# Two-layer hybrid decoder trunk: projections of neighbouring chunks interleaved, and new durations for the build-time scheduler

## The edit

The projections of a chunk become functions, one for each weight tile, and a list `order` says in which order they run. Until now chunk g ran to its last merge gate before chunk g+1 began. Now, from merge tile m1 on, one tile of the next chunk's first five (akv, aq, rk, rq, rv) follows each merge tile: m0, m1, akv', m2, aq', m3, rk', m4, rq', m5, rv', m6, m7, and then the middle tiles (ag', rg', cc', cx', cg', cb'). The loader of `ringA` follows the same list. One more `c4` buffer is given, one fewer `y` (two stay) and one fewer `f` (eleven stay). The scheduler's durations are replaced: a projection's product of eight 512-column matmuls goes from 1.86 to 1.73 us, one of eight 128-column matmuls from 0.78 to 0.43, some DVE, ACT and POOL operations are changed as shown, and a PE result counts as there 0.2 us after the modelled end of its last matmul. The computation and the number of instructions for it stay the same.

```diff
 LAT = 0.12
-PE_SLACK = 0.6
+PE_SLACK = 0.7
+PE_DRAIN = 0.2
 DMA_RATE = 240e3
 DMA_LAT = 2.2
...
-                x = d.end + (lat if (d.eng != eng or d.dma is not None) else (0.0 if eng == "pe" else 0.06))
+                x = d.end + (lat if (d.eng != eng or d.dma is not None) else (0.0 if eng == "pe" else 0.11))
...
+                if eng == "pe":
+                    end += PE_DRAIN
...
-    return 0.17 + n * 0.00082 + 0.08 * ptr
+    return 0.17 + n * 0.00082 + 0.12 * ptr
...
-    return k * max(0.098, n / 2230.0 + 0.003)
+    return k * max(0.04, n / 2370.0)
...
-        c4 = pool(8, [128, 4, CW], BF16, "c4")
+        c4 = pool(9, [128, 4, CW], BF16, "c4")
...
-        y_p = pool(3, [128, 512], BF16, "y")
+        y_p = pool(2, [128, 512], BF16, "y")
...
-        f_p = pool(12, [128, 512], F32, "f")
+        f_p = pool(11, [128, 512], F32, "f")
...
         def loader(ring, names):
-            for gi, grp in enumerate(groups):
+            for gi, nm in names:
+                grp = groups[gi]
...
-                    op0=ALU.mult, op1=ALU.mult), 1100, [xs[j].b, st.b, gpre.b], [hh.b])
+                    op0=ALU.mult, op1=ALU.mult), 1250, [xs[j].b, st.b, gpre.b], [hh.b])
...
-                                                                  scalar2=None, op0=ALU.mult), t_pool(n) * 0.6)],
+                                                                  scalar2=None, op0=ALU.mult), t_pool(n) * 1.22)],
...
-                                                       in1=t0.t[:, 0:n], op0=ALU.mult, op1=ALU.add), n, [uu.b, t0.b, wcv.b], [t0.b])
+                                                       in1=t0.t[:, 0:n], op0=ALU.mult, op1=ALU.add), n + 60, [uu.b, t0.b, wcv.b], [t0.b])
...
-        def proj_flow():
-            for gi, grp in enumerate(groups):
...
+        def tile_rot(gi, grp, nm):
+            slot, wv = yield from w_take(gi, nm)
+            for c in grp:
+                if not c.full and nm == "rq":
+                    continue
+                dst = yield Alloc(c4m if c.meta else c4)
+                if nm == "rk":
+                    c.krT = dst
+                else:
+                    c.qrT = dst
+                for h in range(4):
+                    (ps,) = yield proj(c, slot, wv, h * 128)
+                    W.spawn(ev_rot(c, h, ps, dst, c.rk_ok if nm == "rk" else c.rq_ok), 1, "ev_rot")
+            W.put(slot)
...
+        def tile_m(gi, grp, d):
+            slot, wv = yield from w_take(gi, "m%d" % d)
+            for c in grp:
+                if c.full:
+                    for i, g in enumerate(G_ORDER):
+                        (ps,) = yield proj(c, slot, wv, i * 128)
+                        W.spawn(ev_tm(c, d, g, ps), 1, "ev_tm")
+                if d == 7:
                     W.put(c.hT)
+            W.put(slot)
+
+
+        HEAD = ["akv", "aq", "rk", "rq", "rv"]
+        MID = ["ag", "rg", "cc", "cx", "cg", "cb"]
+        order = [(0, nm) for nm in HEAD]
+        for gi in range(len(groups)):
+            order += [(gi, nm) for nm in MID]
+            nxt = [(gi + 1, nm) for nm in HEAD] if gi + 1 < len(groups) else []
+            for d in range(8):
+                order.append((gi, "m%d" % d))
+                if d >= 1 and nxt:
+                    order.append(nxt.pop(0))
+
+        def proj_flow():
+            for gi, nm in order:
+                grp = groups[gi]
+                if nm == "akv":
+                    yield from tile_akv(gi, grp)
+                elif nm == "aq":
+                    yield from tile_aq(gi, grp)
+                elif nm in ("rk", "rq"):
+                    yield from tile_rot(gi, grp, nm)
+                elif nm == "rv":
+                    yield from tile_rv(gi, grp)
+                elif nm in ("ag", "rg", "cg"):
+                    yield from tile_gate(gi, grp, nm)
+                elif nm == "cc":
+                    yield from tile_conv(gi, grp)
+                elif nm == "cb":
+                    yield from tile_cb(gi, grp)
+                elif nm != "cx":
+                    yield from tile_m(gi, grp, int(nm[1:]))
...
-            yield dve(lambda e: e.tensor_tensor(out=dst, in0=src, in1=dst, op=ALU.mult), 4 * r, [ps.b, c.sag.b], [c.sag.b])
+            yield dve(lambda e: e.tensor_tensor(out=dst, in0=src, in1=dst, op=ALU.mult), 2 * r, [ps.b, c.sag.b], [c.sag.b])
...
-                        op0=ALU.mult, op1=ALU.mult), 512, [z.b, sq.b, gpost.b], [z.b])
+                        op0=ALU.mult, op1=ALU.mult), 620, [z.b, sq.b, gpost.b], [z.b])
...
-        W.spawn(loader(ringA, namesA), 1, "loadA")
-        W.spawn(loader(ringB, namesB), 2, "loadB")
+        W.spawn(loader(ringA, order), 1, "loadA")
+        W.spawn(loader(ringB, [(gi, nm) for gi in range(len(groups)) for nm in namesB]), 2, "loadB")
```

More of the change, by code:

```diff
@@ new lines, in loader @@
+                if l:
+                    yield cast_ok[(l, nm)]
+                kc, n, off = plan[nm]
+                sz = kc * n
+                slot = yield Alloc(ring)
+                dst = slot.t[:, 0:sz]
+                if first:
+                    src = bass.AP(wp_h, l * total + off, [[sz, 128], [1, sz]])
+                    yield Req([("pool", lambda e: e.dma_start(out=dst, in_=src), 0.0)], [], [slot.b], dma=slot.sems[0],
+                              nbytes=sz * 256)
+                    bb = wb_b.setdefault((l, nm), Buf("wb"))
+                    bsrc = bass.AP(wb_h, l * total + off, [[sz, 128], [1, sz]])
+                    box = w_tok(gi, nm)
+                    box[1] = slot
+                    yield Req([("sp", lambda e: e.dma_start(out=bsrc, in_=dst), 0.0)], [slot.b], [bb], dma=slot.sems[2],
+                              nbytes=sz * 256)
+                    W.hit(box[0])
+                else:
+                    bsrc = bass.AP(wb_h, l * total + off, [[sz, 128], [1, sz]])
+                    yield Req([("sp", lambda e: e.dma_start(out=dst, in_=bsrc), 0.0)], [wb_b[(l, nm)]], [slot.b],
+                              dma=slot.sems[1], nbytes=sz * 256)
+                    box = w_tok(gi, nm)
+                    box[1] = slot
+                    W.hit(box[0])
@@ L1114, in load_rot @@
             W.hit(c.rot_ok)
-        def proj_flow():
-            for gi, grp in enumerate(groups):
[L1118 to L1197, removed]
-                        W.spawn(ev_cc(c, ct, ps), 1, "ev_cc")
-                        (ps,) = yield proj(c, wcx, vcx, ct * 128)
-                        W.spawn(ev_cx(c, ct, ps), 1, "ev_cx")
-                W.put(wcc, wcx)
-                slot, wv = yield from w_take(gi, "cg")
-                for c in grp:
-                    if not c.full:
-                        continue
-                    c.cga = yield Alloc(c4m if c.meta else c4)
@@ new lines, in tile_akv @@
+        def tile_akv(gi, grp):
+            for c in grp:
+                yield c.hT_ok
+                c.carried = Tok()
+                c.cc_ok = [Tok() for _ in range(4)]
+                c.ccs = {}
+                c.halo_ok = Tok()
+                c.u_ok = Tok(4)
+                c.cg_ok = Tok(4)
+                c.gc_ok = [Tok() for _ in range(4)]
+                if not c.meta:
+                    W.spawn(carry(c), 1, "carry")
+                else:
+                    W.hit(c.carried)
+            slot, wv = yield from w_take(gi, "akv")
+            for c in grp:
+                (ps,) = yield proj(c, slot, wv, 0)
+                W.spawn(ev_k(c, ps), 1, "ev_k")
+                (ps,) = yield Req([("pe", lambda e, ps, c=c: [proj_tok(c, slot, wv, b, 128, 128, b * 128, ps)(e)
+                                                               for b in range(c.nb)][-1], t_mm(8 * c.nb, 128))],
+                                  [slot.b, c.hT.b], pools=(PS,), slack=0.15)
+                W.spawn(ev_v(c, ps), 1, "ev_v")
+            W.put(slot)
@@ L1207, in proj_flow, with tile_aq @@
+        def tile_aq(gi, grp):
+            slot, wv = yield from w_take(gi, "aq")
+            for c in grp:
+                if c.full:
+                    c.qT = yield Alloc(c4m if c.meta else c4)
                     for ct in range(4):
                         (ps,) = yield proj(c, slot, wv, ct * 128)
-                        W.spawn(ev_gate(c, ct, ps, c.cga, c.cg_ok), 1, "ev_gate")
-                W.put(slot)
-                slot, wv = yield from w_take(gi, "cb")
-                for c in grp:
-                    if not c.full:
-                        continue
-                    for ct in range(4):
-                        (ps,) = yield proj(c, slot, wv, ct * 128)
-                        W.spawn(ev_cb(c, ct, ps), 1, "ev_cb")
@@ L1218, in proj_flow @@
-                W.put(slot)
-                for d in range(8):
-                    slot, wv = yield from w_take(gi, "m%d" % d)
-                    for c in grp:
-                        if not c.full:
-                            continue
-                        for i, g in enumerate(G_ORDER):
```

(83 more changed lines are left out.)

## The program it belongs to

```python
D_MODEL, BATCH, SEQ, DEPTH, N_META, BLOCK = 1024, 16, 2048, 2, 16, 128
def hybrid_layer(x, valid, pos, rel_bias, g_pre, w_in, conv_w, sinks, w_branch, w_out, g_post):
    h = rms_norm(x, g_pre)
    proj = h @ w_in                                                  # (B, Lp, 8448)
    (aq, ak, av, ag, rq, rk, rv, rg, cb, cc, cx, cg, merge) = jnp.split(proj, _split_points(), axis=-1)
    ya = sliding_window_attention(aq, ak, av, sinks, rel_bias, valid) * jax.nn.silu(ag)  # window 128, 8 heads of 64
    yr = retention(rq, rk, rv, valid, pos) * jax.nn.silu(rg)         # rotated q and k, chunk by chunk, a running state
    yc = short_conv_mixer(cb, cc, cx, conv_w, valid) * jax.nn.silu(cg)
    branches = jnp.stack([ya, yr, yc], axis=2)                       # (B, Lp, 3, 512)
    branch_out = jnp.einsum('blgc,gcd->blgd', branches, w_branch)    # (B, Lp, 3, D)
    gates = jax.nn.sigmoid(merge.reshape(B, Lp, N_BRANCH, D_MODEL))
    mixed = jnp.sum(gates * branch_out, axis=2) @ w_out
    return x + rms_norm(mixed, g_post).astype(x.dtype)
# 16 meta tokens lead every sequence; the layer runs DEPTH times
```

## The kernel as it stood

| | |
|---|---|
| time, median of 3 runs (lowest) | 3220.09 us (3214.76) |
| profiled execution, its own time | 3218.84 us |
| its span on the slowest core | 3217.3 us (other cores from 3193.9) |
| PE busy | 2817.3 us (88%) |
| VectorE (DVE) busy | 2064.5 us (64%) |
| ScalarE (ACT) busy | 1153.0 us (36%) |
| GpSimd (POOL) busy | 802.3 us (25%) |
| granted PE clock over the span | 0.966 |

### Its profile

One profiled execution on the slowest core, in us unless ns is written; L12 is line 12 of the kernel. 1 busy time (PEld: TensorE's weight loads), 2 busy tenths in 40 slices (PEclk: granted clock), 3 DMA queues, 4 the chain that ended last, 5 costly groups with the idle time before them and its releaser, 6 DMA issues.

```text
span 3217.3 us, 57036 instructions; the slowest of 8 cores (3193.9 to 3217.3 us)
## 1 busy us (share of the span) xinstructions
PE 2817.3 (88%) x17032; PEld 1370.7 (43%) x17032; DVE 2064.5 (64%) x5086; ACT 1153.0 (36%) x2268; POOL 802.3 (25%) x749
## 2 busy tenths in 40 slices
PE   2887798898998989899898998989899898989996
PEld 1443343443444444444444444444444444444443
DVE  2852764847659394775938568494956759395573
ACT  2422333414343342434334243442424343242332
POOL 1132222231222323121232213223222222312222
PEclk9998899999999999999999999999999999999998
DMA  8769678577653543535354353544435353543533
GB/s 192 180 133 222 173 156 223 162 182 211 161 183 144 189 146 131 207 109 194 135 184 158 105 198 117 197 142 167 165 123 199 119 196 135 178 158 120 192 110 118
DMA packets 98644, 523.88 MB, mean 163 GB/s; under 512 B 11728, under 2 KB 13776, under 8 KB 71448
## 3 DMA queue, kind: packets, MB, share of 16 engines
q1 hardware_dynamic: 92448, 474.80, 43.2%
q0 software_dynamic: 4928, 45.12, 9.2%
q10 hardware_dynamic: 968, 0.31, 0.1%
HBM read 509.13 MB, written 80.30 MB: 183 GB/s over the span
## 4 chain that ended last, share of the span: by engine, by line
PE 56%; DVE 15%; issue 11%; DMA 9%; ACT 5%; POOL 2%; SPq 1%; DVEq 0%; ACTq 0%; POOLq 0%
PE ps L69 54%; DVE f L84 5%; ACT p L75 3%; DMA x<-x 3%; DMA ringA<-w_bf 2%; PE ps L72 2%; DVE f L90 2%; DVE sm L84 2%; DMA ringA<-w_packed 1%; POOL f L87 1%; DVE y L87 1%; DVE x L84 1%; DMA wcv<-conv_w 1%; SPq L111 1%; DMA x<-xs 1%
## 5 line engine op out<-in xcount | busy, mean ns | idle before, releaser
L69 PE MATMUL ps<-hT,ringA 128*128 128x512 bf16 x7808 | 1826.1, 387 | 110.3 <-DVE f L84 52.2
L69 PEld LDWEIGHTS ps<-hT,ringA 128*128 128x128 bf16 x7808 | 754.4, 99 | 1026.0 <-issue 217.0
L90 DVE SCALAR_TENSOR_TENSOR f<-tm,ps 128x512 f32<-128x512 bf16 (+1 forms) x408 | 267.1, 657 | 723.9 <-PE ps L69 714.9
L75 ACT ACTIVATE tm<-ps 128x512 bf16<-128x512 f32 (+1 forms) x408 | 233.2, 573 | 890.0 <-PE ps L69 889.7
L84 POOL TENSOR_TENSOR c<-f 128x512 bf16<-128x512 f32 x256 | 334.7, 1307 | 630.0 <-DVE f L84 403.0
L69 PE MATMUL ps<-c,ringB 128*128 128x512 bf16 x1536 | 361.6, 379 | 1.8 <-POOL c L84 1.6
L75 ACT ACTIVATE f<-ps 128x512 f32<-128x512 f32 (+1 forms) x204 | 116.7, 573 | 517.6 <-PE ps L69 285.6
L75 ACT ACTIVATE p<-ssb,sm 128x256 bf16<-128x256 f32 (+2 forms) x520 | 250.4, 497 | 79.9 <-DVE sm L90 51.5
L84 POOL TENSOR_TENSOR f<-f 128x512 f32<-128x512 f32 (+1 forms) x136 | 164.0, 1206 | 428.2 <-DVE f L90 428.2
L84 DVE TENSOR_TENSOR f<-ps,rot 64x512 f32<-64x512 f32 (+1 forms) x384 | 264.6, 689 | 9.7
L69 PE MATMUL ps<-ringB,c 128*128 128x512 bf16 x1024 | 235.6, 385 | 12.4 <-POOL c L84 8.6
(11 more groups left out here) (124 smaller groups left out, 2557.6 us busy)
## 6 DMA issues: line engine op xcount, KB each, us to landing
ringA<-w_bf SPq DMA_DIRECT2D x150, 1024.0 KB, 6.0
ringA<-w_bf SPq DMA_DIRECT2D x120, 768.0 KB, 4.7
ringB<-w_bf SPq DMA_DIRECT2D x60, 768.0 KB, 5.8
x<-x SPq DMA_DIRECT2D x64, 512.0 KB, 8.5
x<-xs SPq DMA_DIRECT2D x64, 512.0 KB, 6.5
ringB<-w_bf SPq DMA_DIRECT2D x30, 1024.0 KB, 7.0
xs<-x SPq DMA_DIRECT2D x32, 512.0 KB, 3.0
out<-x SPq DMA_DIRECT2D x32, 512.0 KB, 3.0
```

What stands on the lines that cost most here:

```text
L69: self.calls.append(lambda e: e.matmul(*a, **k))
L75: self.calls.append(lambda e: e.activation(*a, **k))
L90: self.calls.append(lambda e: e.scalar_tensor_tensor(*a, **k))
```

## A guess before measuring

The prediction took PE to bound the kernel, its idle time being what could be won. Its sum was 3220 - 100 (half of 200 us idle) - 10 (start and tail) = 3110 us, range 3040 to 3185.

## Measured

Faster: a run takes 7.3% less time than it did.

| | before | after |
|---|---|---|
| time, median | 3220.09 us | 2983.01 us |
| ratio after to before, 95% interval | | 0.9267 [0.9241, 0.9294] |
| profiled execution, its span | 3217.3 us | 2977.4 us |
| PE busy (share) | 2817.3 us (88%) | 2751.1 us (92%) |
| DVE busy (share) | 2064.5 us (64%) | 2040.3 us (69%) |

The account below looks back on a forecast made before the run.

Parts of the forecast that it names:

- The mechanism: Key and query rotation fills DVE (19.4 of 20 us) while PE waits; moving next-chunk work beside merge gates uses DVE's room.
- about half of the 200 us to go: Between first chunks and tail, about half of PE's 200 us idle time was expected to go: 100 us.
- start and tail: Outside the steady windows, start and tail were to gain some 10 us at most.
- the missing y buffer: Attention's last two blocks, with two y buffers, wait for gate ag after the merge; no separate size given.
- a greedy order's other waits: In the new order, a greedy order leaves waits of other kinds; no separate size given.
- The time that could be won: PE's idle time: about 33 us in 400, or 200 us over roughly 2400 us between first chunks and tail.
- the clock had little left to give: In three steady 400 us windows PE's granted clock was already 0.99 to 1.00.
- The feared way to the other side: Attention holds both y buffers until ag, stalling branch products: 13 us for each of 15 chunks, about 3310 us; chance 0.10 slower.

## Review

### Why the prediction had the way right and half the size

**Main cause.** The kernel fell from 3220 to 2983 us because PE has work of another chunk while DVE is full, and because the order in which the instructions are placed was built with durations near those that PE shows in the trace. PE's idle time in the stretch from 600 us to 107 us before the end fell from 221 to 50 us. Both parts are needed (the buffer counts are the new ones throughout): with neither the kernel took 3124 us (0.971 of before), with the interleaved order and the old durations 3084 us (0.958), with the new durations and the old order 3132 us (0.974), with both 2983 us (0.927). So the order is worth 40 us with the old durations and 149 with the new ones.

**The mechanism was right.** The prediction said that rotation of keys and queries fills DVE while PE waits for it, and that beside the merge gates DVE has room. PE waited 63.9 us for rotated results from 600 to 2800 us before; after, no such wait is in the list, and in a window with rotation DVE is busy for 19.29 of 20 us and PE for 20.00. The Trainium skill, Perfetto Trace Analysis, section Optimization Strategy, says that where the most-contended engine changes over time, interleaving the regimes may help. The runs agree: with new durations and buffers on both sides, the order takes the kernel from 3132 to 2983 us, 4.8%.

**The step that failed: "about half of the 200 us to go", with no term for the durations.** The prediction's sum was 3220 less 100 us, half of PE's idle time, and less 10 us for start and tail. Order and buffers with the old durations took off 136 us. That this is close to the 110 forecast is luck: in the old order the buffer counts alone took off 96 us, where the prediction held the missing y buffer for a loss, and the order added 40 to them. The new durations, which the prediction left out of its sum, took off 101 us more in the new order. Putting back only the duration of matmuls (1.86 us for eight of 512 columns, where the trace has 1.73) cost about 55 us of these. The prediction had named a greedy order's other waits as the reason for the half that stays; with the old durations they are there (45.3 us of waits for retention's output alone, from 600 to 2800 us), with only the duration of matmuls put back 14.6 us of these are there, and with all the new figures none. My reading, not tried by itself: a list scheduler that holds PE for slower than it is puts a transpose into PE's queue at a point that PE reaches before DVE has its operand, and PE, whose order was fixed when the kernel was built, stands there. In the old order the same figures gave nothing (0.9739 against 0.9713 with the buffer counts alone), and PE waited 92.8 us for rotation there; a better table may have nothing to rearrange where one engine is full, but that too is a reading and was not tried.

**The time that could be won was undersized too.** The prediction read 200 us from PE's busy share, and held that the clock had little left to give. From 600 us to 107 us before the end, 171 of the 240 us won came off idle time, but 69 us off PE's busy time. Three things make these up, by estimates from the traces. The changed kernel has 88 matmuls fewer in the stretch (13608 and 13520), worth some 15 us. The granted clock, as a share of the upper of its two levels (1.2 and 2.4 GHz), was 0.98 before and 0.99 after: PE worked for 75 us of the stretch at the lower level before and for 36 after, and half of the difference of 39 is some 19 us. The rest is how a wait shows in the profile. Each run of matmuls that ends in a wait shows a tail of about 0.16 us: eight show as 1.89 us, yet sixteen as 3.62, and eight start every 1.73. PE stood 279 times in the stretch before and 44 times after, so the tails make some 38 us. So a PE that stands often looks busier than it is. Instructions for the same time say more: between 1000 and 2600 us there were 8725 matmuls before and 9624 after, 10.3% more, while busy time rose by 7.8%, from 1462.6 to 1576.4 us.

```profile
1000.00:2600.00 1600.00, 1462.62 (x8725) 710.60 (x8723) 1075.81 (x2629) 595.57 (x1150) 406.43 (x334) 0.99 0.44 155
```

```profile
1000.00:2600.00 1600.00, 1576.37 (x9624) 783.41 (x9623) 1170.97 (x2838) 675.51 (x1308) 453.83 (x368) 0.99 0.51 175
```

(First before, then after; PE, then weight loads, each with its instructions.) The Trainium skill, Perfetto Trace Analysis, section Identifying the Most-Contended Engine, warns that the busy share of matmuls is a poor measure of headroom and names, beside the rate of arithmetic, the busy share of weight loads instead. The trace agrees: weight loads rose from 710.6 to 783.4 us, 10.2%, as the matmuls did.

**The feared way to the other side wasn't one.** The prediction's rival was that attention, holding both y buffers (they keep a block's attention or retention output) until attention's gate, ag, is there, ends late and stalls the branch products. Its price was 13 us for each of 15 chunks, 195 us, and its time 3310 us; that is 195 us on top of the forecast of 3110, while on top of the 3220 us before, as the words "more than is saved" have it, it would be some 3415. With a third y buffer put into the changed kernel (and four small sm buffers given up for it) the time was 2988 us, not measurably different from 2983. In the old order fewer y buffers even help: with nothing changed but three cut to two, the kernel before took 3130 instead of 3220 us. PE's waits for retention's output fell from 34.5 to 9.5 us and those for rotation from 63.9 to 46.0 us. That a third block of attention running ahead takes DVE from these two fits the waits, but is not shown, and the two waits fell by 43 us of the 90 gained: where the rest comes from stays open. The gain isn't to be added to the rest, since the new order reaches its time with either count.

**Start and tail** were put at 10 us at most, and the start gave somewhat more. The changed kernel has done 3146 matmuls after 600 us, where the kernel before had done 3048; the 98 between them are worth some 16 us at the pace of the long stretch after (2219.8 us busy for 13520). The tail gave nothing: the last 107 us hold 377 matmuls before and 371 after.

### What to carry to other kernels

When two stages have different full engines, put work of the next tile of data beside the other stage, and build the order with durations read from the trace, the limiting engine's above all (its figures gave 81 of the 101 us here): neither did alone what both did together. In a schedule built greedily, test a smaller buffer count too: here one buffer fewer gave 2.8% in the old order, perhaps because the third let work run ahead that took DVE from what PE waited for. Read what a stall costs from instructions done in a window, not from busy time alone.

### What was not expected

A PE that was interrupted less showed less busy time for the same 17032 matmuls: 2817.3 us before, 2751.1 after, of which the granted clock (0.966 and 0.972) is a part. DVE ran rotation at the same 0.692 us an operation with PE at 20.00 of 20 us beside it as with PE waiting, so nothing in these rows shows the two slowing each other. Taking 1 KB a partition of y buffer away made the kernel before 2.8% faster.
